# Gathering an expert's rows straight into turned form on one Trainium2 core

## The edit

The gather now has the tokens' features as stationary operand (128 columns, every fourth feature of one half) and the one-hot matrix as moving operand (64 columns). Its 16 products write the rows, already turned, into `BY`. The copy to `XG`, the four transposes, and the semaphores between them are gone. The wait for `pgT_sb`, the copy of the turned gates out of `BY`, now stands ahead of the gather.

```diff
@@ ScalarE
             def gathered(item):
 
                 act.wait_ge(xg_ps, item + 1)
-                nc.scalar.activation(XG, BM[:, :], ACT.Copy).then_inc(xg_sb, 1)
-                act.wait_ge(xgT_ps, item + 1)
                 nc.scalar.activation(XGT, BY[:, :].rearrange("p (k s) -> p k s", k=4), ACT.Copy).then_inc(xgT_sb, 1)
@@ TensorE
             def gather(item):
 
                 pe.wait_ge(p_ready, item + 1)
-                for t in range(T):
-                    for h in range(2):
-                        last = nc.tensor.matmul(BM[SLOTS * h:SLOTS * (h + 1), :], GP[:, t, :],
-                                                HN[:, t, h * COLS:(h + 1) * COLS], start=(t == 0), stop=(t == T - 1))
-                last.then_inc(xg_ps, 1)
-
-            def turn_rows(item):
-
-                pe.wait_ge(xg_sb, item + 1)
                 if not (isinstance(item, int) and item == 0):
                     pe.wait_ge(pgT_sb, item + 1)
-                rows = XG.rearrange("p (c k) -> p k c", k=4)
+                rows = HN.rearrange("p t (h c k) -> p t h k c", h=2, k=4)
                 for k in range(4):
-                    last = nc.tensor.transpose(BY[:, k * P:(k + 1) * P], rows[:, k, :], ident)
-                last.then_inc(xgT_ps, 1)
+                    for h in range(2):
+                        for t in range(T):
+                            last = nc.tensor.matmul(BY[:, k * P + h * SLOTS:k * P + (h + 1) * SLOTS],
+                                                    rows[:, t, h, k, :], GP[:, t, :], start=(t == 0), stop=(t == T - 1))
+                last.then_inc(xg_ps, 1)
@@ item
                 scatter_previous(i)
                 if not last:
                     gather(i + 1)
-                    turn_rows(i + 1)
                 pe.wait_ge(act_ready, i + 1)
```

More of the change, by code:

```diff
@@ L229, in hybrid_block_kernel @@
         b_rt = att[:, KD * N_EXPERTS:(KD + 1) * N_EXPERTS]
-        XG = att[:, 512:1024]
         XGT = att[:, 1024:1536].rearrange("p (k s) -> p k s", k=4)
@@ L325, in hybrid_block_kernel @@
         xg_ps = sem("xg_ps")
-        xg_sb = sem("xg_sb")
-        xgT_ps = sem("xgT_ps")
         xgT_sb = sem("xgT_sb")
@@ L952, in _ @@
             gates_turned(claim("gT")).then_inc(full("gT"), 1)
-            turn_rows(0)
             for b in range(5):
@@ L1028, in prepare @@
             def prepare():
+                pe.wait_ge(y_sb, N_EXPERTS + 1)
                 gather(N_EXPERTS)
-                pe.wait_ge(y_sb, N_EXPERTS + 1)
-                turn_rows(N_EXPERTS)
             over_extra_by_period(pe, prepare, lambda m, r, q: item(m, r), n_extra)
```

## The program it belongs to

```python
def moe_ffn(xn, w_router, b_router, w_gate_up, b_gate_up, w_down, b_down):
    ...
    logits = (xt @ w_router + b_router).astype(jnp.float32)
    top_vals, top_idx = lax.top_k(logits, MOE_TOP_K)
    gates = jax.nn.softmax(top_vals, axis=-1)
    ...
    def expert_block(args):
        toks, e = args
        xb = x_pad[toks]
        h = xb @ w_gate_up[e] + b_gate_up[e]
        gate = jnp.minimum(h[:, :D_EXPERT], SWIGLU_LIMIT)
        lin = jnp.clip(h[:, D_EXPERT:], -SWIGLU_LIMIT, SWIGLU_LIMIT)
        glu = gate * jax.nn.sigmoid(SWIGLU_ALPHA * gate)
        return ((lin + 1.0) * glu) @ w_down[e] + b_down[e]
    ...
```

## Where the time went without the edit

| what | kernel before |
|---|---|
| time, median of 3 runs | 1373.35 us |
| span of the profiled execution | 1373.0 us |
| TensorE matmul busy | 1302.8 us (95%) x5380 |
| VectorE busy | 254.1 us (19%) |
| ScalarE busy | 215.3 us (16%) |
| share of the ending chain on TensorE | 93% |
| L926, gather products | x256, 63.5 us, mean 618 ns |
| L937, turned rows | x128, 23.9 us, mean 310 ns, idle before 21.7 us |
| L672, copy to `XG` | x32, 19.1 us |

### One profiled run, no edit

One profiled execution on the slowest core, in us unless ns is written; L12 is line 12 of the kernel. 1 busy time (PEld: TensorE's weight loads), 2 busy tenths in 40 slices (PEclk: granted clock), 3 DMA queues, 4 the chain that ended last, 5 costly groups with the idle time before them and its releaser, 6 DMA issues.

```text
span 1373.0 us, 13388 instructions
## 1 busy us (share of the span) xinstructions
PE 1302.8 (95%) x5380; PEld 552.4 (40%) x5380; DVE 254.1 (19%) x621; ACT 215.3 (16%) x380; POOL 4.5 (0%) x13
## 2 busy tenths in 40 slices
PE   6999999999899999999999999999999999999997
PEld 4764565444533333333333333333333333333332
DVE  0246343111311111111111111111111111111112
ACT  2230231100311111111111111111111111111101
POOL 0000000000000000000000000000000000000000
PEclk9999999999899999999999999999999999999999
DMA  9743343436689999999999999999999999999960
GB/s 314 261 162 135 110 151 108 174 130 242 239 373 403 411 401 414 393 397 404 409 408 406 407 405 406 410 389 400 407 404 411 404 407 407 408 407 384 405 259 32
DMA packets 64973, 452.97 MB, mean 330 GB/s; under 512 B 8849, under 2 KB 16401, under 8 KB 34993
## 3 DMA queue, kind: packets, MB, share of 16 engines
q1 hardware_dynamic: 62112, 448.32, 79.9%
q10 hardware_dynamic: 2768, 4.13, 0.9%
q0 software_dynamic: 64, 0.13, 0.0%
HBM read 451.51 MB, written 1.05 MB: 330 GB/s over the span
## 4 chain that ended last, share of the span: by engine, by line
PE 93%; ACT 4%; DMA 1%; DVE 1%; issue 1%; SPq 0%; ACTq 0%
PE bank L990 32%; PE bank L1014 17%; PE bank L734 15%; PE bank L944 9%; PE bank L722 6%; PE bank L926 5%; PE bank L982 4%; PE bank L937 2%; ACT att L672 1%; ACT att L674 1%; ACT roped L684 1%; PE bank L716 1%; PE bank L917 1%; DMA ring<-in_w_in 1%; PE bank L853 0%
## 5 line engine op out<-in xcount | busy, mean ns | idle before, releaser
L990 PE MATMUL bank<-ring,att 128*64 128x512 f32 x1376 | 304.4, 592 | 0.9 <-ACT att L674 0.9
L990 PEld LDWEIGHTS bank<-ring,att 128*64 128x64 f32 x1376 | 101.6, 137 | 194.1 <-issue 194.1
L1014 PE MATMUL bank<-ring,roped 128*64 128x512 f32 x688 | 154.2, 595 | 15.2 <-ACT roped L684 15.2
L1369 DVE TENSOR_SCALAR att<-bank 128x512 f32<-128x512 f32 x32 | 22.1, 691 | 778.5 <-PE bank L990 778.5
L734 PE MATMUL bank<-ring,hT_m 128*128 128x512 f32 (+2 forms) x384 | 150.4, 547 | 3.8 <-DMA ring<-in_w_in 3.8
L944 PE MATMUL bank<-rot_b,mem_qr 128*128 128x512 f32 x264 | 122.1, 605 | 0.7 <-ACT rot_b L686 0.7
L734 PEld LDWEIGHTS bank<-ring,hT_m 128*128 128x128 f32 x384 | 72.6, 194 | 67.5 <-issue 58.2
L680 ACT ACTIVATE roped<-att 128x512 f32<-128x512 f32 x32 | 20.1, 629 | 459.3 <-DVE att L1369 459.3
L1014 PEld LDWEIGHTS bank<-ring,roped 128*64 128x64 f32 x688 | 48.2, 137 | 104.7 <-issue 94.2
L944 PEld LDWEIGHTS bank<-rot_b,mem_qr 128*128 128x128 f32 x264 | 47.4, 189 | 74.9 <-issue 73.3
L990 PE MATMUL bank<-mem_kv,att 128*64 128x512 f32 x336 | 75.7, 592 | 0.0
(11 more groups left out here) (194 smaller groups left out, 980.3 us busy)
## 6 DMA issues: line engine op xcount, KB each, us to landing
ring<-in_w_gate_up SPq DMA_DIRECT2D x86, 2048.0 KB, 9.4
ring<-in_w_down SPq DMA_DIRECT2D x43, 2048.0 KB, 13.0
mem_kv<-in_w_gate_up SPq DMA_DIRECT2D x21, 2048.0 KB, 10.2
ring<-in_w_in SPq DMA_DIRECT2D x10, 2048.0 KB, 7.8
mem_q<-in_w_down SPq DMA_DIRECT2D x11, 1024.0 KB, 9.2
mem_qn<-in_w_down SPq DMA_DIRECT2D x11, 1024.0 KB, 11.1
hT_m<-in_w_gate_up SPq DMA_DIRECT2D x11, 1024.0 KB, 6.3
mem_k<-in_w_gate_up SPq DMA_DIRECT2D x11, 1024.0 KB, 8.3
```

The lines of the kernel that those rows point to most:

```text
L990: ins = nc.tensor.matmul((BG, BL)[n // 2][SLOTS * (n % 2):SLOTS * (n % 2 + 1), :], lhs, w[k][:, n * COLS:(n + 1) * COLS], start=(j == 0 an ...
L1014: ins = nc.tensor.matmul(BY[SLOTS * n:SLOTS * (n + 1), :], ACT_T[:, k, SLOTS * h:SLOTS * (h + 1)], w[k // 2][:, a:a + COLS], start=(h == 0 ...
L1369: nc.vector.tensor_scalar(GC, BG[:, :], SWIGLU_LIMIT, None, ALU.min).then_inc(clipped, 1)
```

## A guess before measuring

TensorE was taken to bound the experts' part: its stretch grows from 3.22 to 4.6 to 4.7 us, 1.45 us more, 46 us over 31 items and the first gather, plus 2 us for strided loads: 1421 us, between 1406 and 1462.

## On the chip

The kernel now needs 18.1% more time.

The changed kernel takes 1621.56 us (median of 4 runs, 1619.9 to 1622.31) against 1372.98 us for the kernel before on the same chip: 1.1806 times as long, 95% interval 1.1789 to 1.1822, 248.6 us more. That is far above the range of 1406 to 1462 us.

What follows compares the result with a forecast made beforehand.

Steps and rivals of the forecast that it cites:

- What bounds the stretch: Experts' part: TensorE bounds it, holding nearly all of the chain that ends last; the loads wait for its products.
- The new wait, 0.9 us an item: Before the gather: it must wait for the DVE copy of the turned gates, some 0.9 us of new idle time.
- Nothing gets shorter behind the gather: After the gather: the copy to `XGT` still runs beside the turned activations, and 1.42 us still pass until the down products.
- 0.115 us a pass: New gather: 32 passes, each loading 128 stationary columns, at 0.115 us, 3.7 us in all, priced from router and transposes.
- 2 us for the whole kernel: New gather's stationary loads: being strided makes them slightly dearer, 2 us in all.
- The clock, given 15% as a rival: New gather: narrow passes halve the clock to 1.2 GHz in every item, gather alone 5.3 us, time beyond 1470 us; 15%.
- The way to a faster kernel: New gather: loads hide wholly behind 64 moving columns, 0.054 us a pass, 32 passes in 1.7 us, 1354 us; 0.05.

## Afterwards

### Why the prediction was wrong

The prediction had the direction, a kernel slower by 48 us, but not the size: the kernel went from 1372.98 to 1621.56 us. The main cause is the stationary loads of the new gather. They take every fourth 32-bit feature, so each value lies 16 bytes from the last, and such a load paces the passes at 0.234 us instead of 0.11. Alone, with 128 moving columns so that the clock costs nothing, the step between the values costs 122.5 us (1540.6 against 1418.1 us). And with the 64 moving columns of the changed kernel the clock falls to half in every item during this slow stretch, which costs another 81 us. The other 43.7 us are the wait and the 32 passes that the prediction counted. The same kernel with features side by side, nothing else changed, took 1429.5 us; its features meet the wrong rows of the weights, so it shows a time and is not a way out.

- **What bounds the stretch: right.** TensorE's order of work sets the time, and the loads of weights from memory follow. DMA's share fell from about 0.96 to 0.77 in the experts' part as the kernel became slower.
- **The new wait, 0.9 us an item: right.** It is 0.88 us in each of 31 items. With the gather in another bank, so that this wait falls away, it began 1.04 us earlier in each item and the kernel took 1579.9 us.
- **Nothing gets shorter behind the gather: right at full clock.** The turned activations and the copy took 1.34 to 1.42 us with fast loads and wide passes, as before. At half clock they took up to 1.83 us.
- **0.115 us a pass: this is the step that failed.** Measured are 0.234 us; 32 passes take 7.49 us and not 3.7. The price came from the router's products, whose stationary operand lies side by side, and the stride was put in with 2 us for the whole kernel, for which no row was given; it cost 122.5 us. With features side by side the passes took 0.112 us, and with 128 moving columns besides the kernel took 1418.1 us, 43.7 us over the kernel before, where the prediction had counted 46 without the stride. The step between the values was in the diff, and its mark was in the trace of the kernel before. These are the stationary loads of three lines there, with shortest, median and longest duration in ns, first and last start:

```profile
L917 PEld LDWEIGHTS bank<-cst,mem_qr x132: 138/141/143, 365.6 to 1352.6; 128*128 128x128 f32 x132
```

```profile
L937 PEld LDWEIGHTS bank<-cst,att x128: 195/212/220, 366.3 to 1324.8; 128*128 128x128 f32 x128
```

```profile
L897 PEld LDWEIGHTS bank<-att,hT_m x32: 187/192/338, 350.7 to 357.6; 128*128 128x128 f32 x32
```

  L917 turns data that lie side by side, L937 turns every fourth value: 212 ns against 141. L897 is the router. Transposes went on starting about 0.12 us apart in spite of it, and the prediction looked at that spacing alone. A product's load with the same step is longer still, 329 ns against the router's 192, and there it sets the spacing. Why a transpose gets by with so much less was not tried.
- **The clock, given 15% as a rival: it came, by another road.** The rival put the cost into the gather itself, 0.167 us a pass at 1.2 GHz, 5.3 us in all. The measured gather keeps its pace at either clock (0.233 us from start to start at 1.00 and at 0.50); the cost is in what follows, 8.2 to 9.9 us for down products that took 6.9, and 0.4 us for turned activations. The 0.167 was also misread: a count of records in a window includes those that only reach into it (6 of them stand in a microsecond of passes 0.234 us apart). The router's passes at half clock are these:

```profile
354.97 2.92 PE L897 MATMUL bank<-att,hT_m 128*128 128x32 f32 x13
```

  They start 0.213 us apart, so fast loads at half clock would have made the gather 6.8 us (an estimate, 32 passes of 0.213 us) and not 5.3. And the argument that items before had kept the full clock through gaps of 0.7 us left out the dense gather products, of 512 moving columns, right ahead of those gaps. That it matters how much moves through the array is shown by the kernel whose passes move 128 columns instead of 64: its gather is as long (7.54 us) behind the same gap, its clock fell in ten items instead of 31, for 3.4 us each and only inside the gather, its down products took 6.9 us, and it took 1540.6 us. Why with 128 columns it still falls in these ten stays open. The Trainium skill, TensorE: Matmul & The Clock Gate, section "What's actually happening", says that a monitor of recent activity switches the clock between 2.4 and 1.2 GHz; the trace agrees, with 1.00 and 0.50 as its only levels here.
- **The way to a faster kernel: it did not come about.** It needed loads that hide behind 64 moving columns, 0.054 us a pass. It is the other way round: 64 or 128 columns hide behind the load. Even with features side by side and 128 moving columns the kernel stayed 43.7 us above the kernel before: the 32 passes take 3.65 us, where the old gather, its copy and its four transposes took 3.22 us together, and they begin 0.95 us later (1.48 us after the turned gates instead of 0.53).

The Trainium skill, TensorE: Matmul & The Clock Gate, section "LDWEIGHTS (loading the stationary operand)", gives the load as its number of columns divided by 1.2, in ns, so 107 for 128 columns. The kernel with features side by side agrees at full clock (0.112 us from pass to pass) and not at half (0.213); the changed kernel doesn't at either (0.234), and the measurement decides: here the figure held only at full clock, for values side by side or 8 bytes apart (0.118).

### What to carry to other kernels

Count passes before columns: where the moving operand is narrow, each pass costs its stationary load, and turning a dense product into narrow ones to save a transpose pays only if the passes are few. Look at the step between the values of the stationary operand: with 32-bit values a step of 8 bytes cost the load almost nothing here, one of 16 doubled the pass; a price may be taken from a row only if its operand is laid out alike. And look at how little moves through the array in a stretch, even one with PE busy all the time: here moving 128 columns instead of 64 behind the same loads kept the clock up for the dense work behind and took 81 us off. The kernel that showed it writes over half of its own results, so it shows what the clock costs and is not yet a kernel to use.

### What was not expected of the hardware

- The pace of loads with a step of 16 bytes is the same at either clock, 0.233 us from start to start and 329 ns a load, while that of loads side by side is not: 0.112 us and 192 ns at 1.00, 0.213 us and 333 ns at 0.50. So at half clock the step of 16 bytes costs only 0.02 us a pass.
- PE was busy without a gap for 7.5 us and its clock was still halved.
- The clock's fall isn't the same from item to item: it fell in 4 items with features side by side (0.112 us a pass), in 13 with a step of 8 bytes (0.118 us a pass), in all 31 with 16 bytes, and in 10, for 3.4 us each, with 16 bytes and 128 moving columns.
